# A decoder layer on eight cores: head outputs scaled by GpSimd, and four pieces of work in another order

### What does this kernel compute?

```
x = x + 0.5 * swiglu(rmsnorm(x, norm_ffn1), w_ffn1_in, w_ffn1_out)      # D 1024, D_FF 2816
proj = rmsnorm(x, norm_mix) @ w_mix_in        # q, k, v, forget logits, pool and conv inputs
# attention, 8 heads of 64, causal; dcum = cumsum(log_sigmoid(f_logit + b_forget))
sc = q @ k.T * 64**-0.5 + dcum[q] - dcum[k]
y_attn = softmax(where(mask, sc, -inf)) @ v
y_pool = (window means of 2, 4, 8, 16 tokens - u) @ w_pool * pool_scale
y_conv = b_gate * conv3(c_gate * h)
x = x + concat(y_attn, y_pool, y_conv) @ w_mix_out
x = x + 0.5 * swiglu(rmsnorm(x, norm_ffn2), w_ffn2_in, w_ffn2_out)
out = rmsnorm(x, norm_final)
```

### What does the change do?

Heads 0 to 5 end on VectorE with two adds, and GpSimd multiplies by the inverse; heads 6 and 7 stay on VectorE. VectorE's `attended` stands one round later in the rounds of heads 4 to 6, ahead of the split of that round's turned weights, and `half_low(3)` and `turned_lo(3)` change places. At the start there are 8 fill-ins ahead of chunk 0 and 2 behind it, in place of 6 and 5; ScalarE makes the second high parts of the first weights ahead of square 2, and the high parts of chunks 2 and 3 ahead of square 5; VectorE makes their low parts without a step between. At the end the last group is turned between the two halves of the down projection ahead of it. Two semaphores of the forget gate are merged into one, which moves no work.

```diff
-WARM_SPREAD = 6
-WARM_BETWEEN = 5
+POOL_HEADS = HEADS - 2
+WARM_SPREAD = 8
+WARM_BETWEEN = 2
@@ gpsimd
+            def head_scale(h):
+                own, _ = head_rows(h % 2)
+                pool.wait_ge(inv_spread, h + 1)
+                pool.wait_ge(y_summed, h + 1)
+                pool.tensor_tensor(out=y[own, h // 2, :], in0=y_low[own, :], in1=r_heads[own, h, :],
+                                   op=ALU.mult).then_inc(y_ready, 1)
+
+            for h in range(4):
+                head_scale(h)
             pool.wait_ge(key_taken, 6)
             pool.dma_start(gain_final[:, :], gain_in).then_inc(gain_loaded, 16)
+            for h in range(4, POOL_HEADS):
+                head_scale(h)
@@ scalar
             x_hi(0)
+            w0_hi(1)
             first_square(2)
-            w0_hi(1)
             first_square(3)
             first_roots(2)
             x_keep(0)
             first_square(4)
+            x_hi(1)
             first_square(5)
             first_roots(3)
-            x_hi(1)
             first_square(6)
             x_keep(1)
@@ vector, start
-            x_lo(1, (0,))
+            x_lo(1)
             first_inverse(3)
-            x_lo(1, (1,))
@@ vector, attended(h)
-                r = r_heads[:, h, :]
                 dve.wait_ge(pv_ready, h + 1)
-                dve.wait_ge(inv_spread, h + 1)
                 dve.wait_ge(low_copied, h + 1)
                 link(add(y_low[own, :], weighed(h)[hi, LO, :], y_low[own, :]))
-                link(add(y_low[own, :], weighed(h)[hi, HI, :], y_low[own, :]))
-                mul(y[own, h // 2, :], y_low[own, :], r[own, :]).then_inc(y_ready, 1)
+                summed = add(y_low[own, :], weighed(h)[hi, HI, :], y_low[own, :])
+                if h < POOL_HEADS:
+                    summed.then_inc(y_summed, 1)
+                else:
+                    link(summed)
+                    dve.wait_ge(inv_spread, h + 1)
+                    dve.wait_ge(y_ready, h)
+                    mul(y[own, h // 2, :], y_low[own, :], r_heads[own, h, :]).then_inc(y_ready, 1)
@@ vector, rounds
+            turned_lo(3)
             half_low(3)
-            turned_lo(3)
-            attended(2)
             for h in range(4, HEADS - 1):
                 maximum(h + 1)
                 inverse_sum(h)
+                attended(h - 2)
                 turned_lo(h)
-                attended(h - 1)
+            attended(5)
             inverse_sum(7)
             turned_lo(7)
             attended(6)
@@ tensor, end
             down2(GROUPS - 3, (1,))
-            down2(GROUPS - 2)
+            down2(GROUPS - 2, (0,))
             turn2(GROUPS - 1)
+            down2(GROUPS - 2, (1,))
             down2(GROUPS - 1)
```

More of the change, by code:

```diff
@@ L393, in trunk @@
         pool_parts_split = sem("pool_parts_split")
-        forget_abs, forget_exp, forget_sum = sem("forget_abs"), sem("forget_exp"), sem("forget_sum")
+        forget_abs, forget_powers, forget_sum = sem("forget_abs"), sem("forget_powers"), sem("forget_sum")
         forget_log, forget_lost = sem("forget_log"), sem("forget_lost")
-        forget_inv, forget_ready = sem("forget_inv"), sem("forget_ready")
+        forget_ready = sem("forget_ready")
         forget_rows, decay_summed = sem("forget_rows"), sem("decay_summed")
@@ L403, in trunk @@
         inv_spread = sem("inv_spread")
-        low_copied = sem("low_copied")
+        low_copied, y_summed = sem("low_copied"), sem("y_summed")
         pv_ready, y_ready, output_done = sem("pv_ready"), sem("y_ready"), sem("output_done")
@@ L971, in _ @@
             act.wait_ge(forget_abs, 1)
-            act.activation(f_b[:, :, :], f_a[:, :, :], ACT.Exp, scale=-1.0).then_inc(forget_exp, 1)
+            act.activation(f_b[:, :, :], f_a[:, :, :], ACT.Exp, scale=-1.0).then_inc(forget_powers, 1)
             act.wait_ge(forget_sum, 1)
@@ L976, in _ @@
             act.wait_ge(forget_lost, 1)
-            act.activation(f_b[:, :, :], f_a[:, :, :], ACT.Exp, scale=-1.0).then_inc(forget_inv, 1)
+            act.activation(f_b[:, :, :], f_a[:, :, :], ACT.Exp, scale=-1.0).then_inc(forget_powers, 1)
             value_part(8)
@@ L1226, in x_scale, with x_lo @@
                     .then_inc(x_scaled, 1)
-            def x_lo(q, parts=(0, 1)):
-                for j in parts:
+            def x_lo(q):
+                for j in range(2):
                     for i, c in enumerate((2 * q, 2 * q + 1)):
@@ L1543, in _ @@
             split_lo(w_a, N_CC)
-            dve.wait_ge(forget_exp, 1)
+            dve.wait_ge(forget_powers, 1)
             dve.tensor_scalar(fc, fb, 1.0, None, ALU.add).then_inc(forget_sum, 1)
@@ L1557, in _ @@
                 width *= 2
-            dve.wait_ge(forget_inv, 1)
+            dve.wait_ge(forget_powers, 2)
             link(mul(fc, fc, fb))
```

### What does the profiler show before the change?

The page is one execution under the profiler, slowest core; times in us unless marked ns, Lnnn a source line. Parts: engine busy times, 40 slices in busy tenths (PEclk is TensorE's granted clock), DMA queues, the critical chain, the costliest instruction groups (busy, mean ns, idle before and its releaser), DMA issues.

```text
span 918.6 us, 11603 instructions; the slowest of 8 cores (916.9 to 918.6 us)
## 1 busy us (share of the span) xinstructions
PE 905.7 (99%) x4446; PEld 760.6 (83%) x4446; DVE 669.1 (73%) x998; ACT 455.7 (50%) x705; POOL 7.4 (1%) x23
## 2 busy tenths in 40 slices
PE   8999999999999999999999999999999999999996
PEld 7988888888888888888888888888889998768885
DVE  5798676676676766666568787678835875779996
ACT  7745434344443434433444444466633634588773
POOL 0000000000000000000000000000200000000000
PEclk9999999999999999999999999999999999999999
DMA  8123333643332432322998222332402424789970
GB/s 266 57 69 126 102 116 104 206 126 110 109 103 69 131 115 99 103 69 81 317 307 309 98 81 93 126 125 81 148 5 89 171 105 163 240 309 316 344 254 23
DMA packets 28440, 134.69 MB, mean 147 GB/s; under 512 B 2561, under 2 KB 2625, under 8 KB 16866
## 3 DMA queue, kind: packets, MB, share of 16 engines
q1 hardware_dynamic: 27746, 132.45, 43.5%
q10 hardware_dynamic: 288, 0.79, 0.3%
q0 software_dynamic: 352, 0.73, 0.3%
HBM read 113.25 MB, written 20.71 MB: 146 GB/s over the span
## 4 chain that ended last, share of the span: by engine, by line
PE 96%; ACT 1%; DVE 1%; issue 0%; DMA 0%; DVEq 0%; ACTq 0%
PE ps L1827 89%; PE ps L2165 2%; PE ps L2051 1%; PE ps L1864 1%; PE ps L2157 1%; PE ps L2114 1%; PE ps L2135 0%; PE ps L1850 0%; ACT square_junk L732 0%; PE ps L2053 0%; PE ps L1855 0%; DVE minus_max L1635 0%; PE ps L2247 0%; PE ps L2116 0%; ACT xc_B L684 0%
## 5 line engine op out<-in xcount | busy, mean ns | idle before, releaser
L1827 PE MATMUL ps<-xc_T,op 128*128 128x512 f32 x960 | 224.1, 389 | 0.0
L1827 PE MATMUL ps<-xc_B,op 128*128 128x512 f32 (+1 forms) x1008 | 215.6, 369 | 1.9 <-DVE xc_B L1159 1.8
L1827 PEld LDWEIGHTS ps<-xc_T,op 128*128 128x128 f32 x960 | 180.2, 188 | 37.4
L1827 PE MATMUL ps<-op,op 128*128 128x512 f32 x924 | 209.6, 389 | 0.0
L1827 PEld LDWEIGHTS ps<-xc_B,op 128*128 128x128 f32 x1008 | 176.4, 188 | 34.2 <-DVE xc_B L1159 2.2
L1827 PEld LDWEIGHTS ps<-op,op 128*128 128x128 f32 x924 | 173.5, 188 | 36.0
L684 ACT ACTIVATE op<-raw 128x512 fp32r<-128x512 f32 x205 | 127.0, 624 | 88.3 <-PE ps L1827 85.1
L1159 DVE TENSOR_TENSOR op<-raw,op 128x512 fp32r<-128x512 f32 x205 | 139.7, 688 | 39.7 <-ACT op L684 39.4
L684 ACT ACTIVATE part<-ps 128x512 f32<-128x512 f32 x80 | 47.9, 598 | 124.6 <-PE ps L1827 124.5
L684 ACT ACTIVATE op<-zone 128x512 fp32r<-128x512 f32 x77 | 48.6, 631 | 100.6 <-PE ps L1827 98.4
L1159 DVE TENSOR_TENSOR op<-zone,op 128x512 fp32r<-128x512 f32 x77 | 53.2, 691 | 47.7 <-ACT op L684 47.7
(11 more groups left out here) (204 smaller groups left out, 927.0 us busy)
## 6 DMA issues: line engine op xcount, KB each, us to landing
raw<-in_w_in SPq DMA_DIRECT2D x43, 1024.0 KB, 8.5
raw<-hidden SPq DMA_DIRECT2D x14, 1024.0 KB, 5.4
hidden<-blocks SPq DMA_DIRECT2D x11, 1280.0 KB, 7.2
raw<-in_w_out SPq DMA_DIRECT2D x11, 1024.0 KB, 11.4
zone<-in_w_out SPq DMA_DIRECT2D x8, 1024.0 KB, 12.8
raw<-in_wm_in SPq DMA_DIRECT2D x8, 1024.0 KB, 5.2
hidden<-blocks SPq DMA_DIRECT2D x11, 512.0 KB, 3.3
raw<-hidden SPq DMA_DIRECT2D x7, 768.0 KB, 4.1
```

The source lines that it names most:

```text
L1827: ins = pe.matmul(dst, w_of(a, k), x_of(b, k), start=first and k == ks[0] and (a, b) == PASSES[0], stop=last and k == ks[-1] and (a, b) == ...
```

### How long did it take before?

| | us |
|---|---|
| time, median of 3 runs | 921.95 (921.78 to 922.09) |
| profiled execution, time | 920.4 |
| profiled execution, span of the slowest core | 918.6 |
| TensorE busy | 905.7 (99%) |
| VectorE busy | 669.1 (73%) |
| ScalarE busy | 455.7 (50%) |
| GpSimd busy | 7.4 (1%) |
| chain that ended last | TensorE 96%, ScalarE 1%, VectorE 1% |

### Did it help?

The kernel needs nearly the same time, 0.37% less.

The changed kernel took 918.12 us (median of 5, 917.62 to 918.80), the kernel before 921.95 us: ratio 0.9963, 95% interval 0.9948 to 0.9977, so 3.4 us less by the ratio. The forecast was 920.2 us, with 919.0 as its lower end. Executions in which the cores of one die ran at a lower granted clock (down to 0.81) are left out of every ratio, and of the medians and counts of the experiments.

The account below looks back on a forecast made before the run. TensorE was taken to bound the kernel (busy 905.7 of 918.6 us), so only its waits could be won: 1.0 + 0.3 + 0.5 = 1.8 us off 921.95 us, giving 920.2 us, between 919.0 and 921.6.

Parts of the forecast that it names:

- 1.0 at the end: Last down projection: half of the one ahead fills TensorE's 1.0 us wait for its split hidden block; all 1.0 us off.
- 0.3 at the start: Start: earlier high parts bring the second quarter about 0.7 us forward; a later copy holds TensorE, so about 0.3 us stays.
- 0.5 in attention: Heads 4 to 6: without adds and product ahead, the maximum starts earlier and rounds become TensorE's own; 0.5 us off.
- The feared case: Late GpSimd products cost 0.5 us in each of four rounds, later copy 1.0 us: about 923.9 us; slower by over 0.2%: 0.05.
- one of 0.2 us for an exponential: Attention, heads 4 to 6: a turn waits for the exponential behind VectorE's next maximum; one such listed wait of 0.2 us.
- the second quarter 0.7 us earlier: Start: TensorE waited 1.5 us for split x blocks ahead of this quarter; earlier high parts bring it forward about 0.7 us.
- The copy: Start, on ScalarE: frees the banks, stands behind one more square and a chunk 3 wait; expected near 28.6 us, holding TensorE.

### Why was the prediction wrong?

The forecast said 1.8 us faster (1.0 at the end, 0.3 at the start, 0.5 in attention), 920.2 us with 919.0 us as the lower end. The kernel took 918.12 us against 921.95 us, 3.4 us less by the ratio of 0.9963. The main cause is two TensorE stretches, each 1.2 us shorter. First scores to output product went from 47.3 to 46.1 us, because VectorE's adds and products no longer stand ahead of the next head's maximum. First turn of the second feed-forward block to the end went from 92.4 to 91.2 us, because the split of the last turned block now runs under six matmuls. With only these two parts of the change the kernel was at a ratio of 0.9973 (0.9964 to 0.9982). Some 0.9 us remains, and the start has a part in it that is not measured sharply. A little may be the draw of the executions: 3 of the 4 of the kernel before in this comparison, and 30 of 51 later, lay in the upper of the two groups described below, 1.56 us above the lower one; that makes 0.25 us, an estimate.

- **The place of the gains was right for attention and end.** The kernel wins where TensorE waits, and GpSimd's slower product (0.46 us against 0.28 us) costs nothing, since it is used two rounds later. The feared case, the spread of the inverse and the weighing waiting for GpSimd, did not occur: no wait of TensorE for it is in the list after.
- **Attention was mis-sized: 0.5 us forecast, 1.2 us measured.** The forecast said rightly that the maximum would start some 0.8 us earlier and the rounds would become TensorE's own. The step that failed is the size: the 0.5 us was not worked out, and the only wait named for it was one of 0.2 us for an exponential. What counted was the length of a round. Three rounds took 3.84, 3.63 and 3.85 us, and TensorE is listed as busy for 3.6 to 3.7 us of each, because a busy matmul group stretches over small waits inside it. With the changed order and GpSimd they took 3.37, 3.39 and 3.37 us, with TensorE busy throughout: its work is 3.4 us at most, and the 1.19 us above it was the chain through VectorE, in which two adds and a product stood ahead of the next maximum. With the order changed and all products left on VectorE the stretch took 46.5 us; so 0.8 us is the order's and 0.4 us GpSimd's on top of it.
- **The end was right in its mechanism and 0.2 us short.** The listed wait of 1.02 us is gone. With this move alone the stretch lost 1.2 us and the kernel was at 0.9987. The weight loads tell the same: they stood idle for 1.23 us behind the turn, as the row of the kernel before shows, and the listed wait of the matmuls is the shorter of the two.

```profile
907.42 0.37 PEld L2247 LDWEIGHTS ps<-ident,hid 128*128 128x128 f32 x2
909.02 2.87 PEld L1827 LDWEIGHTS ps<-w_rows,hid_t 128*128 128x128 f32 x18 [1.23 <-issue]
```

- **The start was wrong in its mechanism.** The forecast gave 0.3 us to the earlier high parts: the second quarter 0.7 us earlier, and the copy that frees the banks so late (near 28.6 us, in place of 27.80 us) that it holds TensorE. TensorE of core 0 before, then TensorE, the weight loads and ScalarE's copy of core 0 after:

```profile
14.62 6.33 PE L1827 MATMUL ps<-xc_B,op 128*128 128x256 f32 x48 [0.30 <-DVE xc_B L1159]
...
24.47 4.58 PE L1827 MATMUL ps<-xc_B,op 128*128 128x256 f32 x36 [1.49 <-DVE xc_B L1159]
...
36.38 1.91 PE L1864 MATMUL ps<-ident,x_nat 128*128 128x128 f32 x16
```

```profile
14.40 6.00 PE L1842 MATMUL ps<-xc_B,op 128*128 128x256 f32 x48 [0.64 <-DVE xc_B L1171]
...
23.41 4.58 PE L1842 MATMUL ps<-xc_B,op 128*128 128x256 f32 x36 [0.98 <-DVE xc_B L1171]
25.91 2.03 ACT L696 ACTIVATE bt<-ps 128x512 f32<-128x512 f32 x4
28.00 1.73 PEld L1879 LDWEIGHTS ps<-ident,x_nat 128*128 128x128 f32 x16 [0.22 <-ACT bt L696]
...
31.62 4.57 PE L1842 MATMUL ps<-xc_B,op 128*128 128x256 f32 x36 [0.22 <-DVE xc_B L1171]
36.04 1.91 PE L1879 MATMUL ps<-ident,x_nat 128*128 128x128 f32 x16
```

Counted from the first product, the second quarter came 0.84 us earlier (9.01 in place of 9.85 us). The copy ended at 27.94 us, not near 28.6 us, and held TensorE for only 0.22 us. What took most of the rest back was a wait that the forecast did not have, for the low parts of the third quarter (listed with 0.22 us, though 0.45 us went between the two turns around it): at the second of these turns (36.04 in place of 36.38 us) 0.12 us was left. From the first product to the first sigmoid it was 30.9 us before and 30.8 us after.
- **The fill-ins had no term in the forecast.** They act on the core whose first chunk of x lands late, and so on the slowest core. With attention and end changed and the old start kept, such a core waited 0.92 us behind six fill-ins, its turns then took 1.97 us for a chunk in place of 1.04 us, and its first product began at 16.37 us; with two more fill-ins and nothing else changed, a core whose chunk was later still began at 14.94 us.
- **The median was taken for a typical execution.** The time is that of the slowest of eight cores. The kernel before lies in two groups: 30 of 51 executions above 921.1 us, with a median of 922.0 us, and 21 with a median of 920.5 us. The rows that the forecast was built on came from one of the lower group (920.4 us), in which no core was late (the first squares began at 4.5 to 5.3 us), so they could not show what the start costs at 921.95 us. With eight fill-ins ahead of chunk 0, in three kernels, 5 of 26 executions lie in the upper group (the changed kernel's times raised by its 2.4 us); in the four other kernels with six, raised likewise, 20 of 41. Fewer executions with a late core are worth (0.59 - 0.19) x 1.56 us, an estimate of 0.6 us on the mean. It hangs on the mark: at 921.0 us it would be 8 of 26, and the estimate 0.4 us. The ratios of the full change and of the one without the start differ by 0.9 us, with intervals that overlap. That the start gains at all in the measured time is thus likely and not shown: alone it was at 0.9995 (0.9986 to 1.0004), and two more fill-ins alone at 0.9996 (0.9987 to 1.0005). How its gain divides between the fill-ins ahead, the fewer behind and the orders stays open.

### What carries over to other kernels?

Where two engines are equally full in a repeated round, measure the round from start to start and compare it with the bare work of the engine that should bound it; the list of waits holds only a small part of the difference. Reorder first, since moving the adds and the product behind the next maximum gave 0.8 us, and move the small product to the idle engine second, for 0.4 us. Where the time is that of the slowest core, look at the first transfers of all the cores and at several executions: bridging a wait with fill-ins can leave the average core as it was and still bring the late core forward.

### What did the runs show of the hardware?

In the first 16 us TensorE did the same work at two rates. With chunk 0 in time, eight turns of a chunk dropped from 1.91 us (start 9.24 us) to 1.04 us (start 12.61 us) on core 0 of the kernel before. With a wait of 0.92 us ahead of the first turns, the second ones still took 1.81 us at 13.90 us, and the fill-ins behind them were quick only at 15.55 us: a wait of less than a microsecond went with some 3 us more at the slow rate, and the first product began at 16.37 us in place of 14.62 us. All four cores with such a wait (0.71 to 1.00 us) did this. A wait of 0.27 us behind eight fill-ins did not. Nor did a longer wait once TensorE was quick, here on the slowest core of the changed kernel:

```profile
10.01 1.09 PE L1879 MATMUL ps<-ident,x_nat 128*128 128x128 f32 x8 [0.25 <-DVE x_nat L1236]
...
12.36 1.09 PE L1879 MATMUL ps<-ident,x_nat 128*128 128x128 f32 x8 [0.82 <-DVE x_nat L1236]
```

These rates are read from durations; the granted clock reads 1.00 in the windows of this stretch (6.50 to 12.50 us), so that the slow rate is the clock is not shown by the profile itself. The Trainium skill, "TensorE: Matmul & The Clock Gate", Part 1, says that the slow clock is the default, that activity releases it, and that the moment differs from run to run. The durations agree: on every core of the kernel before the turns became quick after some work, and the moment differed between cores too, for without any such wait the eight turns of chunk 0 took 1.20 us on core 1 and 1.91 us on core 0 of the same execution.

The landing of the first chunk differs between cores by up to 2.2 us: the first square began at 4.5 to 5.3 us in the trace of before, and at 4.2 to 6.4 us in that of the kernel with the end changed alone, whose latest core, core 3, was also the slowest, at 919.3 us.
